# Row-tiled y for all experts, given back by products over 64 rows in two row groups

## The chip, the cores and the metric

One core of a Trainium2 chip runs the whole program in one launch. The metric is the device time of one execution in microseconds (us). Before the change it is 1020.24 us, the median of three runs (1020.12, 1020.24 and 1022.21).

## The reference

The program is one layer of a decoder for 512 prompt tokens and 8 sample tokens of width 1024, all in float32. Three gated branches (short convolution, stick-breaking attention, attention to a memory) are merged, and a mixture of experts is added. Only the last part matters here. A router picks one of 4 groups and then 2 of its 8 experts for each token, with a gate for each. An expert computes

```
h_e = silu(x_norm @ w1[e]) * (x_norm @ w3[e])      # 1024 -> 512
y_e = (h_e @ w2[e]) * gate                         # 512 -> 1024
out[token] = x1[token] + the sum of its two y_e
```

There are 32 experts, each with 2 MB of w1, of w3 and of w2. All 32 are run, one after the other, for the tokens that chose them, up to 64 tokens ("slots") per expert.

## The kernel before

The expert loop begins near 555 us of the span and runs to its end. The weights of expert n go to one of three buffer sets (n modulo 3). SyncE issues their loads in the order of the experts; w1 and w3 go in halves, and each half waits until the products that read its buffer last are done (`up_ps`), w2 waits for `y2_ps`. One queue carries all of it.

The order of TensorE's work is written out by hand in the loop `for n in range(NE)` (from L1579). For expert n it does, in this order: the up and gate products (`up_and_gate`, L1500 and L1501, two column halves of the array side by side); one give-back of an earlier pair of experts (`give`, L1585); four transposes of `up_sb` (`turn_up`); four transposes of the gathered rows of a later pair (`turn_rows`, L836 is the helper of both); a second give-back (L1602); and the down products (`down`, L1561 and L1562), which wait for `act_t` and for the bank that the expert before used (`rest_ok`). Every eighth expert a small group for the 8 sample tokens follows (`give_few`, L1575).

The down products leave y in one PSUM bank (`bank(7)`) as 128 rows of 512: rows 0 to 63 are the 64 slots with the lower 512 columns of y, rows 64 to 127 the same slots with the upper 512. ScalarE first copies 8 rows of each half for the sample tokens (`stash`, L2047). Then it writes y times its gate, rounded to the 4-byte type `fp32r`, which TensorE multiplies in one pass (`top`, L2053). VectorE computes what the rounding left over (`y_rest_out`, L2847), so that rounded part plus remainder is y. Both lie in `y_sets`, of which there are three. For experts 0 to 30 each of these steps is two operations over 64 rows: the rounded lower half goes to rows 0 to 63 of `y_sets[:, 0, :]` and its remainder to rows 64 to 127 of the same; for the upper half it is the other way round in `y_sets[:, 1, :]`. For expert 31 each step is one operation over 128 rows (L2074, L2909): the rounded part of both halves in `[:, 0, :]`, the remainder in `[:, 1, :]`.

`spread` is a 0/1 matrix made by GpSimd (L791): 128 rows (the 64 slots, twice) by 512 prompt tokens. A give-back for 128 tokens multiplies it with `y_sets` and so brings y from slots to tokens. With the layout of experts 0 to 30 one product over 128 rows sums rounded part and remainder for 512 columns, so `give_back` (L1521 to L1526) has two products. For expert 31 `give_last` (L1528 to L1535) has four products over 64 rows, upper and lower rows in turn, into two banks. A `give` covers two experts, 128 tokens and 1024 columns, and there are four for each pair of experts. VectorE adds the result to the running sum `x1` (L2853). After the loop TensorE gives back experts 30 and 31 tile by tile (L1619 to L1639), the token tiles in the order 2, 0, 1, 3; the tiles are stored as they are done.

A last part for experts with more than 64 tokens (`n_extra`) follows in the code and has nothing to do for these inputs.

Of the kernel before, what the change touches and what calls it, by code (L numbers as in the profile page):

```python
# [14 lines left out]
F32 = mybir.dt.float32  # L15
# [3 lines left out]
ALU = mybir.AluOpType  # L19
ACT = mybir.ActivationFunctionType  # L20
# [19 lines left out]
NE = NG * EPG  # L40
# [26 lines left out]
CAP = 64  # L67
# [24 lines left out]
def build(nc, io):  # L92
    ctx = ExitStack()
    with ctx:
        start = -(-nc.sbuf_base // 64) * 64
        at = {}
# [192 lines left out]
        first = route("first", [1])  # L289
# [58 lines left out]
        def bank(b, n=1):  # L348
            return acc_all[:, b * 512:(b + n) * 512]
# [10 lines left out]
        def tok(tt):  # L360
            return slice(tt * P, tt * P + rows(tt))
# [472 lines left out]
        def _(pe):  # L834
# [685 lines left out]

            def give_back(t, hot, y, out, first=True, last=True):  # L1521

                for half in range(2):
                    mm = pe.matmul(bank(out + half), spread[hot][:, tok(t)], y_sets[y][:, half, :], start=first, stop=last,  # L1524
                                   skip_group_check=True)
                return mm  # L1526

            def give_last(t, out):  # L1528
# [147 lines left out]
        def _(act):  # L1676
# [371 lines left out]
                                   scale=slot_gate[at, n:n + 1]).then_inc(few_in, 1)  # L2048

            def top(y, gate):  # L2050
                for half in range(2):
                    at = slice(CAP * half, CAP * (half + 1))
                    act.activation(y_sets[y][at, half, :], bank(7)[at, :], ACT.Copy, scale=gate[at, :]).then_inc(top_ok, 1)  # L2053

            for n in range(NE):
                act.wait_ge(upt_ps, n + 1)
                if n >= 1:
                    act.wait_ge(actt_ok, 3 * n)
                sigmoid_up()
                act.wait_ge(y2_ps, n + 1)  # L2060
                if n == 0:
                    act.wait_ge(ids_ok, 3)
                if n == 2:
                    act.wait_ge(ids_ps, 3)
                if n >= BATCH and n % BATCH == 0:
                    act.wait_ge(few_ps, n // BATCH)
                if 0 < n < NE - 1:
                    stash(n)
                if n >= 3:
                    act.wait_ge(back_ps, PIECES * ((n - 3) // 2 + 1))  # L2070
                if n < NE - 1:
                    top(n % 3, slot_gate[:, n:n + 1])
                else:
                    act.activation(y_sets[n % 3][:, 0, :], bank(7), ACT.Copy, scale=slot_gate[:, n:n + 1]).then_inc(top_ok, 2)  # L2074
                if n == 0:
                    act.wait_ge(pool_step, POOL_CONSTS + 4)
                if n == 0:
                    act.wait_ge(rest_ok, 1)
                    stash(n)
# [24 lines left out]
        def _(dve):  # L2104
# [736 lines left out]
                    dve.tensor_tensor(act_t[:, c, :], gate_h[:, c, :], up[:, c, CAP:P], ALU.mult).then_inc(actt_ok, 1)  # L2841

            def y_rest_out(y, gate, tops):
                for half in range(2):
                    dve.wait_ge(top_ok, tops + half + 1)
                    at, to = slice(CAP * half, CAP * (half + 1)), slice(CAP * (1 - half), CAP * (2 - half))
                    last = dve.scalar_tensor_tensor(out=y_sets[y][to, half, :], in0=bank(7)[at, :], scalar=gate[at, :],  # L2847
                                                    in1=y_sets[y][at, half, :].bitcast(F32), op0=ALU.mult, op1=ALU.subtract)
                last.then_inc(rest_ok, 1)

            def add_back(t, pair):

# [17 lines left out]
            for n in range(NE):  # L2870
                dve.wait_ge(up_ps, 2 * n + 2)
                if n >= 1:
                    dve.wait_ge(upt_ps, n)
                if n == 0:
                    dve.tensor_copy(up_sb[:, :], bank(5)).then_inc(up_ok, 1)
                else:
                    dve.wait_ge(ids_ok, 3)
                    up_out(slot_rs[:, n:n + 1])
                if n == 0:
                    over_first()  # L2880
                dve.wait_ge(sig_ok, n + 1)
                if n >= 1:
                    dve.wait_ge(y2_ps, n)
                act_out(3 * n)
                if n == 0:
                    dve.wait_ge(ids_ps, 2)
                    dve.tensor_copy(slots[:, 1:3, 0:NE], bank(2)[:, 0:2 * NE].rearrange("p (a b) -> p a b", a=2)).then_inc(ids_ok, 1)
                    rows_out(0, 0)
                    over_places()
                    over_blocks()  # L2890
                    rows_out(0, 1)
                    over_rows()
                elif n == 1:
                    rows_out(1, 0)
                    rows_out(1, 1)
                    dve.wait_ge(ids_ps, 3)
                    link(rows_found(PAIRS, EXTRA // 2, bank(0)))
                    dve.tensor_copy(slots[:, :, NE:BLOCKS], bank(0)[:, 0:3 * EXTRA].rearrange("p (a b) -> p a b", a=3)
                                    ).then_inc(over_ok, 1)
                elif n + 2 < NE:  # L2900
                    rows_out(n // 2 + 1, n % 2)
                if n >= 2:
                    added(2 * (n - 2))
                    added(2 * (n - 2) + 1)
                if n < NE - 1:
                    y_rest_out(n % 3, slot_gate[:, n:n + 1], 2 * n)
                else:
                    dve.wait_ge(top_ok, 2 * NE)
                    dve.scalar_tensor_tensor(out=y_sets[n % 3][:, 1, :], in0=bank(7), scalar=slot_gate[:, n:n + 1],  # L2909
                                             in1=y_sets[n % 3][:, 0, :].bitcast(F32), op0=ALU.mult, op1=ALU.subtract  # L2910
                                             ).then_inc(rest_ok, 1)
                if n == 1:
                    link(dve.memset(few_hot[:, :, :], 0.0))
                    dve.wait_ge(pool_step, POOL_CONSTS)
                    for i in range(QUADS):
                        groups = NE // QUADS - (i == QUADS - 1)
                        dve.tensor_tensor(few_hot[COLS * i:COLS * i + NB, 0:groups, :],
                                          bc(few_tok[0:NB, :].unsqueeze(1), [NB, groups, NB]),
                                          bc(slot_tok[0:NB, i:QUADS * groups:QUADS].unsqueeze(2), [NB, groups, NB]), ALU.is_equal
                                          ).then_inc(hot_ok, 1)  # L2920
                    link(dve.tensor_scalar(few_last[:, :], tok_row[:, 0:COLS + NB], 1.0, None, ALU.is_equal))
                    for half in range(2):
                        at = slice(CAP * half, CAP * (half + 1))
                        dve.tensor_scalar(few_last[at, COLS * half:COLS * half + NB], few_tok[at, :], slot_tok[at, NE - 1:NE], None,
                                          ALU.is_equal).then_inc(hot_ok, 1)
                if n >= BATCH and n % BATCH == 0:
                    add_few(n // BATCH - 1)
# [17 lines left out]
            with dve.If(n_extra > 0):  # L2945
                dve.wait_ge(tail_ok, 1)
                dve.sem_inc(back_ok, 1)
                with dve.Fori(0, EXTRA // 2) as i:
                    with dve.If(n_extra > 2 * i):
                        for half in range(2):  # L2950
                            dve.wait_ge(xgt_ps, NE + half + 1 + 2 * i)
                            turned_rows(0, half)
                        for j in range(2):
                            dve.wait_ge(up_ps, 2 * (NE + j + 1) + 4 * i)
                            dve.wait_ge(upt_ps, NE + j + 2 * i)
                            dve.wait_ge(spread_ok, NE + j + 1 + 2 * i)
                            up_out(slot_now[:, j, 2:3])
                            dve.wait_ge(sig_ok, NE + j + 1 + 2 * i)
                            dve.wait_ge(y2_ps, NE + j + 2 * i)
                            act_out(3 * (NE + j) + 6 * i)  # L2960
                            y_rest_out(j, slot_now[:, j, 1:2], 2 * (NE + j) + 4 * i)
                            for t in range(PIECES):
                                dve.wait_ge(back_ps, PIECES * (PAIRS + j) + t + 1 + 2 * PIECES * i)
                                add_back(t, (PIECES * j + t) % 2)
                        dve.wait_ge(back_ok, PIECES * (PAIRS + 2) + 2 * PIECES * i)
                        dve.sem_inc(carried_dve, 1)
                dve.sem_inc(extra_done, 1)
# [57 lines left out]
```

## Time and profile before

| what | value |
|---|---|
| median of three runs | 1020.24 us |
| the profiled execution's own time | 1021.91 us |
| its span, first to last instruction | 1020.0 us |
| busy: PE, PE weight loads, DVE, ACT, POOL | 984.8, 674.3, 582.3, 349.4, 168.4 us |
| L1524, products of `give_back` | 248, 73.6 us |
| L2053, ScalarE's copies of y over 64 rows | 62, 42.4 us |
| L2847, VectorE's remainders over 64 rows | 62, 46.5 us |
| granted TensorE clock, mean | 0.998 of full speed |

PE is TensorE, PEld its weight loads, DVE is VectorE, ACT ScalarE, POOL GpSimd, SP SyncE. The ends of products are modelled in this profile and products are pipelined, so the durations of neighbours overlap; the distance from one start to the next tells more than a duration. The DMA share is the mean busy share of the 16 DMA engines. Times inside the span are counted from its start.

### The profile page before, as it was taken

The page shows a single profiled execution, that of the slowest core. Times are in us where ns is not written, and L with a number is a line of the kernel's source. Part 1 is how long each engine was busy: PE and PEld are TensorE (multiplying, and loading weights), DVE is VectorE, ACT ScalarE, POOL GpSimd, SP SyncE. Part 2 cuts the span into 40 slices and gives each one's busy share as a digit, 9 for nine tenths or more (in the row PEclk, how much of TensorE's full clock was granted, in tenths as well). Part 3 has the DMA queues.
Part 4 walks back from the last instruction along what each step waited for, and adds up shares of the span by engine and source line. Part 5 has one row for each costly group of instructions (what it writes and reads, how often), then busy time and mean ns, then how long its engine had stood idle before and what let it go on. Part 6 is the DMA issues. An engine that isn't in the chain of part 4 may idle for free.

```text
span 1020.0 us, 15627 instructions
## 1 busy us (share of the span) xinstructions
PE 984.8 (97%) x6275; PEld 674.3 (66%) x6275; DVE 582.3 (57%) x1054; ACT 349.4 (34%) x533; POOL 168.4 (17%) x203
## 2 busy tenths in 40 slices
PE   8999999999998999999999999999999998998997
PEld 8999999989887888999685444443444443333343
DVE  7987546787776556443547555444454543443444
ACT  7644332265566544234232212222222112212221
POOL 3000000113417733000001211101111111110111
PEclk9999999999999999999999999999999999999999
DMA  5323621748653411850667999999999999999994
GB/s 212 123 85 107 247 104 42 250 141 314 213 201 114 146 63 62 322 204 16 240 231 289 372 426 428 426 424 426 427 425 425 428 424 427 428 427 425 428 416 175
DMA packets 53918, 282.70 MB, mean 277 GB/s; under 512 B 7862, under 2 KB 8134, under 8 KB 34136
## 3 DMA queue, kind: packets, MB, share of 16 engines
q1 hardware_dynamic: 44120, 255.88, 62.6%
q0 software_dynamic: 7392, 21.09, 6.3%
q10 hardware_dynamic: 2336, 4.74, 1.2%
q8 instruction: 51, 0.84, 0.3%
q14 instruction: 19, 0.16, 0.0%
HBM read 278.28 MB, written 7.51 MB: 280 GB/s over the span
## 4 chain that ended last, share of the span: by engine, by line
PE 59%; SPq 18%; DVE 7%; DMA 6%; POOL 4%; issue 3%; ACT 2%; POOLq 0%; DVEq 0%; ACTq 0%
PE acc_all L869 15%; SPq L569 14%; PE acc_all L1500 11%; PE acc_all L1561 6%; PE acc_all L912 5%; PE acc_all L1078 4%; PE acc_all L1309 4%; PE acc_all L836 4%; PE acc_all L1524 3%; DMA w_c<-in_w 3%; SPq L609 3%; POOL beta L459 2%; DMA w_b<-in_w 2%; POOL vals L711 1%; DMA query<-q_dram 1%
## 5 line engine op out<-in xcount | busy, mean ns | idle before, releaser
L869 PE MATMUL acc_all<-xn_hi,w_hi 128*128 128x260 f32 x640 | 132.4, 288 | 3.2 <-DVE gate_sb L2410 2.6
L869 PE MATMUL acc_all<-xn_hi,w_lo 128*128 128x260 f32 x640 | 128.8, 283 | 0.0
L869 PE MATMUL acc_all<-xn_lo,w_hi 128*128 128x260 f32 x640 | 128.4, 282 | 0.0
L791 POOL TENSOR_SCALAR spread<-tok_row,slots 128x512 fp32r<-128x512 f32 x32 | 50.0, 1567 | 367.6 <-PE acc_all L1524 360.4
L869 PEld LDWEIGHTS acc_all<-xn_hi,w_hi 128*128 128x128 f32 x640 | 99.1, 189 | 9.7 <-DVE gate_sb L2410 4.9
L869 PEld LDWEIGHTS acc_all<-xn_lo,w_hi 128*128 128x128 f32 x640 | 98.6, 188 | 0.0
L869 PEld LDWEIGHTS acc_all<-xn_hi,w_lo 128*128 128x128 f32 x640 | 98.5, 188 | 0.0
L2047 ACT ACTIVATE few<-acc_all,slots 8x512 f32<-8x512 f32 x62 | 42.1, 679 | 144.1 <-PE acc_all L1562 123.8
L2847 DVE SCALAR_TENSOR_TENSOR y_set<-acc_all,slots,y_set 64x512 fp32r<-64x512 f32 x62 | 46.5, 750 | 77.0 <-ACT y_set L2053 76.5
L2832 DVE TENSOR_SCALAR up_sb<-acc_all,slots 128x512 f32<-128x512 f32 x31 | 23.3, 751 | 111.4 <-PE acc_all L1501 111.4
L1500 PE MATMUL acc_all<-w_b,xg_t 128*64 128x512 f32 x176 | 78.4, 594 | 3.5 <-DMA w_b<-in_w 3.5
L2041 ACT ACTIVATE gate_h<-acc_all 128x256 f32<-128x256 f32 x32 | 12.3, 384 | 199.2 <-PE acc_all L836 199.2
L1500 PE MATMUL acc_all<-w_a,xg_t 128*64 128x512 f32 x168 | 74.6, 594 | 5.0 <-DMA w_a<-in_w 5.0
L1501 PE MATMUL acc_all<-w_b,xg_t 128*64 128x512 f32 x176 | 78.4, 594 | 0.0
L1501 PE MATMUL acc_all<-w_a,xg_t 128*64 128x512 f32 x176 | 78.2, 594 | 0.0
L1500 PE MATMUL acc_all<-w_c,xg_t 128*64 128x512 f32 x160 | 71.2, 594 | 5.3 <-DMA w_c<-in_w 5.3
L2853 DVE TENSOR_TENSOR x<-x,acc_all 128x1024 f32<-128x1024 f32 x63 | 74.0, 1213 | 1.0 <-PE acc_all L1533 0.9
L1524 PE MATMUL acc_all<-y_set,spread 128*128 128x512 f32 x248 | 73.6, 417 | 0.0
L1501 PE MATMUL acc_all<-w_c,xg_t 128*64 128x512 f32 x160 | 71.3, 594 | 0.0
L1524 PEld LDWEIGHTS acc_all<-y_set,spread 128*128 128x128 f32 x248 | 41.9, 189 | 30.9 <-issue 25.6
L1500 PEld LDWEIGHTS acc_all<-w_b,xg_t 128*64 128x64 f32 x176 | 23.6, 137 | 55.3 <-issue 46.9
L1500 PEld LDWEIGHTS acc_all<-w_a,xg_t 128*64 128x64 f32 x168 | 22.5, 137 | 54.3 <-issue 48.1
(440 smaller groups left out, 2178.4 us busy)
## 6 DMA issues: line engine op xcount, KB each, us to landing
w_b<-in_w SPq DMA_DIRECT2D x42, 1024.0 KB, 25.1
w_a<-in_w SPq DMA_DIRECT2D x41, 1024.0 KB, 24.2
w_c<-in_w SPq DMA_DIRECT2D x40, 1024.0 KB, 27.5
w_raw<-in_w_in SPq DMA_DIRECT2D x52, 512.0 KB, 3.6
w_a<-in_w SPq DMA_DIRECT2D x10, 2048.0 KB, 25.7
w_b<-in_w SPq DMA_DIRECT2D x10, 2048.0 KB, 27.3
w_c<-in_w SPq DMA_DIRECT2D x10, 2048.0 KB, 28.8
w_br<-in_w_branch SPq DMA_DIRECT2D x24, 256.0 KB, 5.1
```

Of the source, the lines that this page charges most:

```text
L569: sp.dma_start(tiles[j][:, ks, :], dram[e][:, ks, :]).then_inc(w13_ld[j][part], 16)
L791: pool.tensor_scalar(spread[n % 2][:, :], tok_row[:, :], slot_tok[:, n:n + 1], None, ALU.is_equal).then_inc(spread_ok, 1)
L836: return pe.transpose(out, in_, ident[0:k, 0:k])
L869: mm = pe.matmul(out[:, a, :], w[:, slot, k, :], x[:, k, a * HALF_TOK:(a + 1) * HALF_TOK], start=first, stop=last)
L912: mm = pe.matmul(out[:, 0:HALF_TOK], w[wp][:, kk, :], x[xp][:, kk, :], start=first and kk == 0 and s == 0, stop=kk == KH - 1 and s == 2, s ...
L1500: pe.matmul(bank(5)[0:CAP, :], lhs, up_w[:, k, :], start=(k == 0), stop=(k == KD - 1))
L1501: mm = pe.matmul(bank(5)[CAP:P, :], lhs, w3_sb[w][:, k, :], start=(k == 0), stop=(k == KD - 1))
L1524: mm = pe.matmul(bank(out + half), spread[hot][:, tok(t)], y_sets[y][:, half, :], start=first, stop=last, skip_group_check=True)
L1561: pe.matmul(bank(7)[0:CAP, :], act_t[:, c, :], w2_sb[w][:, c, 0:DE], start=(c == 0), stop=(c == CW - 1))
L2047: act.activation(few[n // QUADS % 2][half][strip:strip + NB, :], bank(7)[at, :], ACT.Copy, scale=slot_gate[at, n:n + 1]).then_inc(few_in, 1)
L2847: last = dve.scalar_tensor_tensor(out=y_sets[y][to, half, :], in0=bank(7)[at, :], scalar=gate[at, :], in1=y_sets[y][at, half, :].bitcast(F ...
L2853: dve.tensor_tensor(x1[:, t, :], x1[:, t, :], bank(2 * pair, 2), ALU.add).then_inc(back_ok, 1)
```

## The change

For every expert, ScalarE writes the rounded y in one operation over 128 rows and VectorE the remainder in one operation over 128 rows, in the layout that expert 31 had. `give_back` becomes four products over 64 rows, upper and lower row group in turn, like `give_last`. VectorE waits for ScalarE once per expert, and the counts of that semaphore are adjusted. The part for more than 64 tokens is changed in the same way.

```diff
             def give_back(t, hot, y, out, first=True, last=True):
-                for half in range(2):
-                    mm = pe.matmul(bank(out + half), spread[hot][:, tok(t)], y_sets[y][:, half, :], start=first, stop=last,
-                                   skip_group_check=True)
+                for part in range(2):
+                    for half in range(2):
+                        at = slice(CAP * half, CAP * (half + 1))
+                        mm = pe.matmul(bank(out + half), spread[hot][at, tok(t)], y_sets[y][at, part, :],
+                                       start=first and part == 0, stop=last and part == 1, skip_group_check=True)
                 return mm
...
             def top(y, gate):
-                for half in range(2):
-                    at = slice(CAP * half, CAP * (half + 1))
-                    act.activation(y_sets[y][at, half, :], bank(7)[at, :], ACT.Copy, scale=gate[at, :]).then_inc(top_ok, 1)
+                act.activation(y_sets[y][:, 0, :], bank(7), ACT.Copy, scale=gate).then_inc(top_ok, 1)
...
-                if n < NE - 1:
-                    top(n % 3, slot_gate[:, n:n + 1])
-                else:
-                    act.activation(y_sets[n % 3][:, 0, :], bank(7), ACT.Copy, scale=slot_gate[:, n:n + 1]).then_inc(top_ok, 2)
+                top(n % 3, slot_gate[:, n:n + 1])
...
             def y_rest_out(y, gate, tops):
-                for half in range(2):
-                    dve.wait_ge(top_ok, tops + half + 1)
-                    at, to = slice(CAP * half, CAP * (half + 1)), slice(CAP * (1 - half), CAP * (2 - half))
-                    last = dve.scalar_tensor_tensor(out=y_sets[y][to, half, :], in0=bank(7)[at, :], scalar=gate[at, :],
-                                                    in1=y_sets[y][at, half, :].bitcast(F32), op0=ALU.mult, op1=ALU.subtract)
-                last.then_inc(rest_ok, 1)
+                dve.wait_ge(top_ok, tops + 1)
+                dve.scalar_tensor_tensor(out=y_sets[y][:, 1, :], in0=bank(7), scalar=gate, in1=y_sets[y][:, 0, :].bitcast(F32),
+                                         op0=ALU.mult, op1=ALU.subtract).then_inc(rest_ok, 1)
```

## Rows read from the trace of the kernel before

**Rows 1.** Stretches: length; busy us (count) per engine; clock, DMA share, GB/s.
```profile
580.00:800.00 220.00, 220.00 (x1058) 91.30 (x1056) 107.98 (x211) 49.76 (x80) 32.90 (x24) 1.00 1.01 426
800.00:968.00 168.00, 155.78 (x734) 62.77 (x730) 73.89 (x137) 36.92 (x59) 21.61 (x16) 1.00 1.01 427
```

**Rows 2.** Waits from 590 to 1000 us: who <- whom, us in total, times, longest.
```profile
PE acc_all L1500 <- DMA w_c<-in_w: 5.3, 5, 1.4
```

**Rows 3.** Weight loads of 560 to 580 and 680 to 720: count, KB, us to landing.
```profile
w_b<-in_w SPq DMA_DIRECT2D x4, 1024.0 KB, 9.7
...
w_c<-in_w SPq DMA_DIRECT2D x4, 1024.0 KB, 25.2
```

**Rows 4.** Chain that ended last, in order of time: start, length, what.
```profile
590.85 1.12 PE acc_all L1524 x4
...
617.69 1.12 PE acc_all L1524 x4
...
631.12 1.14 PE acc_all L1524 x4
...
677.92 0.98 PE acc_all L1575 x8
...
981.09 17.21 DMA w_b<-in_w
998.34 0.64 PE acc_all L1500
1000.28 1.12 PE acc_all L1524 x4
```

**Rows 5.** Instructions in order of time, ScalarE, VectorE and TensorE, experts 30 and 31.
```profile
993.57 1.39 ACT L2053 ACTIVATE y_set<-acc_all,slots 64x512 fp32r<-64x512 f32 x2
994.29 1.51 DVE L2847 SCALAR_TENSOR_TENSOR y_set<-acc_all,slots,y_set 64x512 fp32r<-64x512 f32 x2 [2.79 <-ACT y_set L2053]
...
1002.97 0.61 PE L1561 MATMUL acc_all<-w_b,act_t 128*64 128x512 f32 x1 [0.15 <-DVE act_t L2841]
...
1006.71 0.69 ACT L2074 ACTIVATE y_set<-acc_all,slots 128x512 fp32r<-128x512 f32 x1 [4.40 <-PE acc_all L1562]
1007.43 0.75 DVE L2909 SCALAR_TENSOR_TENSOR y_set<-acc_all,slots,y_set 128x512 fp32r<-128x512 f32 x1 [1.44 <-ACT y_set L2074]
```

**Rows 6.** Instructions in order of time, the last give-backs and the last adds.
```profile
1007.53 1.19 PE L1524 MATMUL acc_all<-y_set,spread 128*128 128x512 f32 x4
1008.65 0.73 PE L1533 MATMUL acc_all<-y_set,spread 64*128 64x512 f32 x4
1008.99 0.40 PE L1533 MATMUL acc_all<-y_set,spread 64*128 64x512 f32 x2
1009.32 1.98 PE L1627 MATMUL acc_all<-x,ident 128*128 128x512 f32 x4
...
1012.39 0.63 PE L1524 MATMUL acc_all<-y_set,spread 128*128 128x512 f32 x2
1013.72 2.55 DVE L2853 TENSOR_TENSOR x<-x,acc_all 128x1024 f32<-128x1024 f32 x2 [0.38 <-PE acc_all L1533]
```

**Rows 7.** Instructions in order of time, TensorE, the gives of one expert.
```profile
631.05 1.21 PE L1524 MATMUL acc_all<-y_set,spread 128*128 128x512 f32 x4
631.39 0.62 PE L1524 MATMUL acc_all<-y_set,spread 128*128 128x512 f32 x2
632.09 0.63 PE L836 MATMUL acc_all<-ident,up_sb 128*128 128x128 f32 x4
632.91 1.17 PE L1524 MATMUL acc_all<-y_set,spread 128*128 128x512 f32 x4
634.02 0.64 PE L1561 MATMUL acc_all<-w_c,act_t 128*64 128x512 f32 x1
```

**Rows 8.** Weight loads over 64 rows: all (ns min/median/max), and one group's four.
```profile
L1533 PEld LDWEIGHTS acc_all<-y_set,spread x16: 182/184/186, 1008.6 to 1014.4; 64*128 64x128 f32 x16
...
1008.65 0.30 PEld L1533 LDWEIGHTS acc_all<-y_set,spread 64*128 64x128 f32 x4 [0.36 <-issue]
```

More of the change, by code:

```diff
@@ L2904, in _ @@
                     added(2 * (n - 2) + 1)
[L2905 to L2911, printed above, removed]
+                y_rest_out(n % 3, slot_gate[:, n:n + 1], n)
                 if n == 1:
@@ L2960, in _ @@
                             act_out(3 * (NE + j) + 6 * i)
-                            y_rest_out(j, slot_now[:, j, 1:2], 2 * (NE + j) + 4 * i)
+                            y_rest_out(j, slot_now[:, j, 1:2], NE + j + 2 * i)
                             for t in range(PIECES):
```

## The prediction

> **What bounds the kernel now.** I read the page first: engine shares, the forty slices, the chain that ended last. TensorE (PE) stands at 97% and the DMA engines at 9 tenths or more for the whole second half, so the page leaves open which of the two sets the pace of the expert loop, where all of the change lies. The table by stretches decides it [rows 1]: from 580 to 800 us PE never idles, yet from 800 to 968 it is busy for 155.78 of 168 us, while the DMA engines are full in both (share 1.01, 426 and 427 GB/s). What ends PE's idle time there is a weight transfer [rows 2]. So the transfers are the bound, and PE starts with a lead of full buffers and uses it up. The queue behind them gets deeper and not shallower: a load issued at 573 us takes 9.7 us to land, one issued near 700 us takes 25.2 [rows 3]. A PE that is a little later frees buffers a little later, and the queue has that much in hand.
>
> How much later PE may be comes from the chain [rows 4]. Two successive first give-backs start 13.43 us apart (617.69, 631.12) where nothing is waited for. From the first of expert 2 (590.85) to the first of expert 31 (1000.28) are 29 such steps, 389.5 us, and three steps (experts 8, 16, 24) carry one more small group of 0.98 us: 392.4 us of work in 409.4 us. PE's room is 17.0 us, or 0.59 us per expert. The last weights land at 998.3 (981.09 + 17.21) and PE starts on them at 998.34. Only what comes behind that point can move the end, unless the 17.0 us are used up.
>
> **The change part by part.** *ScalarE.* Of experts 0 to 30 two copies over 64 rows become one over 128 rows. The pair takes 1.39 us; the one over 128 rows that expert 31 already has takes 687 ns [rows 5]. So 31 x 0.70 = 21.7 us of ScalarE go. *VectorE.* Two remainders, 1.51 us the pair, become one of 750 ns, the size that expert 31's has [rows 5]: 31 x 0.76 = 23.6 us go, and one wait per expert. All of this I cost at nothing. For expert 30 the pair ends at 995.80 (994.29 + 1.51), and the first products that need it, the down products of expert 31, start at 1002.97, held there by act_t and not by y [rows 5]. A result 1.5 us earlier is taken up no sooner. Expert 31 itself has the single forms already. No DMA and no GpSimd instruction is moved; the give-backs still count up the same semaphore after their last product.
>
> *TensorE, the products.* 124 give-backs of two products over 128 rows become 124 of four over 64 rows: 248 products and 248 weight loads more. What counts is whether an upper and a lower product run side by side. The trace has four such groups already, the last expert's. Four products start as two pairs: 1008.65, 1008.99, and the next shape at 1009.32 [rows 6]. So one pair costs 0.34 as the first of its shape. A product over 128 rows does exactly the same: 631.05 to 631.39 is 0.34, and the three steps from there to 632.09 are 0.23 each [rows 7]. Pairs at that rhythm would make a give of two experts (four products now, four pairs after) as long as before. What is not shown is a third pair in a row. By the nearest rows a pair costs at least the 0.23 of the full-height product, which streams the same 512 columns, and at most the 0.34 of the first interval. Nothing in the rows lets a pair be shorter than 0.23, so there is no gain below nothing. I take 0.23 for the second and later intervals, because the four weight loads of a group, 0.184 us each, are all over within 0.30 us, so the last two began while the first pair was at work [rows 8].
>
> *TensorE, the shapes.* Now a give and the transposes beside it have one shape, 128 by 128, and weights are fetched ahead across that border. After, rows are cut in two for the give and whole for the transposes. A border between shapes costs 0.33 from the start of the last product (1008.99 to 1009.32) where 0.23 is the rhythm, so 0.10 more, and there are two more borders per expert.
>
> *Per expert.* First give: 0.34 + 0.23 + 0.23 + 0.33 = 1.13, where 631.05 to 632.09 is 1.04: 0.09 more. Border from the transposes to the second give: 0.10 more. Second give: 1.13 where 632.91 to 634.02 is 1.11, since it has a border behind it already: 0.02 more. Sum 0.21 us. Over 29 experts that is 6.1 us of the 17.0, so the transfers still set the pace, and PE reaches the last weights no later. Without that cover, these 6.1 us would stand in the time.
>
> *Behind the last weights.* Expert 31: the first give 0.09 later moves the transposes, the sigmoid and act_t with them; the second give's 0.12 hides behind act_t, which holds the down products for 0.15 us now [rows 5]. So 0.09 us. Then the last give-backs [rows 6]. Four products and the two pairs behind them take 1007.53 to 1009.32, 1.79 us; six pairs in one shape take 0.34 + 4 x 0.23 + 0.33 = 1.59: 0.20 less. The product of the few tokens before 1012.39 gets a border behind it: 0.10 more. From 1012.39 to the start of the last pair of tile 1 it is 0.56 + 0.34 = 0.90 now, and 0.34 + 0.23 + 0.23 = 0.80 after: 0.10 less. So the add of tile 1, at 1013.72, starts 0.20 earlier. Tile 3's products gain more, but its add then stands behind that of tile 1: 1013.52 + 1.22 = 1014.74 instead of 1015.05 (the two adds end at 1016.27 and take 1.22 each at most), so 0.31 less. Together with expert 31: 0.2 us less, with bounds of 0.3 less and, at 0.34 for each interval, 3 more. That upper end: a give is 1.35, the expert costs 0.31 + 0.10 + 0.24 = 0.65, 29 of them 18.9, which is 1.9 over the room; expert 31 adds 0.65, and the tail 0.24 + 0.10 + 0.12 = 0.46.
>
> The profiled execution took 1021.91 us with a span of 1020.0, 1.9 us around it. It is 1.7 us above the median of 1020.24, which one of the three timed runs exceeds by 2.0. The difference of 0.2 applies to either: 1021.7 for that execution, **1020.0 us** for the median.
>
> **The rivals.** *First, slower: the weight loads of later pairs are not hidden.* If the loads of a pair must wait until the products on the same rows have finished, a later interval is 0.19 of load [rows 8] and 0.23 of product, 0.42. A give takes 0.34 + 0.42 + 0.42 + 0.33 = 1.51, an expert 0.47 + 0.10 + 0.40 = 0.97 more. It decides from 0.59 per expert on: 29 x 0.97 = 28.1 is 11.1 over PE's room, PE becomes the bound, and with 0.97 for expert 31 and 0.56 + 0.10 + 0.28 = 0.94 behind it the time is 1033. Against it stand the loads begun under running products in rows 8, and in rows 7 the rhythm of 0.23 of full-height products, each with its own weights of 128 columns. For it: no row shows a third pair. Chance 6%.
> The Trainium skill (TensorE: Matmul & The Clock Gate, The mechanism) says that weight loads overlap running products only where the row group differs, which is this rival. By that rule the time would be the 1033 above; the trace disagrees, as far as two pairs can show it (rows 8), and so would the 0.23 of rows 7.
>
> *Second, slower: the change does not do what it says, and upper and lower products run one after the other in long rows.* Eight products take 0.34 + 6 x 0.23 + 0.33 = 2.05; an expert costs 1.01 + 0.10 + 0.94 = 2.05 more, 59.5 in all, 42.5 over the room; with 2.05 for expert 31 and 1.18 + 0.10 + 0.82 behind it, 1067. The rows of the last expert speak against it in all its groups. Chance 3%.
>
> *Third, faster: the shorter way from the down products to y counts.* It would need a wait that ScalarE or VectorE ends late. Behind the last weights these are act_t's 0.15 and little else, and in the loop all idle time of PE ends on transfers. With the tail's 0.3 and all of the 0.15 the time would be 1019.7; to pass 2 us, the transfers would have to end sooner, and their bytes and rate are the same. Chance of more than 2 us: 4%.
>
> **How the numbers follow.** The forecast has 87% (1018.6 to 1023.2: 0.3 and the spread of the three timed runs below, the 0.34 bound above), the rivals 6, 3 and 4. A measurement of this kernel can tell 0.2% (2.0 us) from no change. Of the forecast's 87% I give 3 to pairs near 0.34, where the time passes 1022.3; so slower is 6 + 3 + 3 = 12%, faster 4%, within 84%. The range of 1018.6 to 1023.6 leaves out the first two rivals and part of the third, some 12%.
>
> **What would show it.** Right: the DMA share from 580 to 960 is still 1.01, the last weights land about 22 us before the end of the span, PE's idle time between 800 and 968 falls from 12 to about 6 us, a first give takes 1.13 us, steps without a wait 13.64 us. ScalarE's copies of y number 32 at 0.69 us and VectorE's remainders 32 at 0.75. Wrong: a step of 14.0 us or more with no idle time of PE left before the last weights (then the pairs do not keep the rhythm, first or second rival), or a last transfer that lands at another time against the start of the loop.

## The result and the profile after

The changed kernel takes 1022.75 us (median of 20 runs, 1021.14 to 1024.98), the kernel before 1021.47 beside it (20 runs, 1019.69 to 1023.66). The ratio is 1.0014, interval 1.0008 to 1.0020: 1.4 us slower, where 0.2 us faster was forecast. The time lies inside the range of the prediction and inside the 0.2% that it called the same, but on the other side of no change.

The loop first: stretches of the kernel after and its waits from 590 to 1001 us, with the columns of [rows 1, 2].

```profile
580.00:800.00 220.00, 219.36 (x1146) 88.48 (x1146) 92.53 (x189) 38.87 (x64) 30.36 (x22) 1.00 1.01 426
800.00:968.00 168.00, 164.43 (x858) 66.62 (x856) 68.46 (x134) 29.15 (x48) 24.14 (x17) 1.00 1.01 426
...
PE acc_all L1500 <- DMA w_c<-in_w: 2.5, 3, 1.2
PE acc_all L1500 <- DMA w_a<-in_w: 1.6, 2, 1.1
PE acc_all L1500 <- DMA w_b<-in_w: 1.1, 2, 0.6
```

The DMA engines are as full as before, and every wait of PE is still one for weights. PE's idle time from 800 to 968 us falls from 12.2 to 3.6 us. PE's instructions of one expert, in order of time (to be read beside [rows 7]), and the loads of PE's weights (PEld) at the first border:

```profile
633.67 1.19 PE L1526 MATMUL acc_all<-y_set,spread 64*128 64x512 f32 x8
634.79 0.75 PE L836 MATMUL acc_all<-ident,up_sb 128*128 128x128 f32 x4
635.91 1.19 PE L1526 MATMUL acc_all<-y_set,spread 64*128 64x512 f32 x8
637.03 0.64 PE L1563 MATMUL acc_all<-w_c,act_t 128*64 128x512 f32 x1
...
634.01 0.42 PEld L1526 LDWEIGHTS acc_all<-y_set,spread 64*128 64x128 f32 x4
634.79 0.56 PEld L836 LDWEIGHTS acc_all<-ident,up_sb 128*128 128x128 f32 x4 [0.36 <-DVE up_sb L2829]
635.91 0.76 PEld L1526 LDWEIGHTS acc_all<-y_set,spread 64*128 64x128 f32 x8 [0.17 <-issue]
```

A give of eight products over 64 rows takes 1.12 us from its start to the next shape, as long as the rhythm of full-height products makes it: the pairs run side by side. The groups of y and the products (busy us, mean ns) of the kernel after:

```profile
L1526 PE MATMUL acc_all<-y_set,spread 64*128 64x512 f32 x496 | 74.4, 417 | 0.0
L2842 DVE SCALAR_TENSOR_TENSOR y_set<-acc_all,slots,y_set 128x512 fp32r<-128x512 f32 x32 | 24.0, 751 | 83.7 <-ACT y_set L2053 83.7
L2053 ACT ACTIVATE y_set<-acc_all,slots 128x512 fp32r<-128x512 f32 x32 | 22.0, 688 | 11.1 <-PE acc_all L1564 10.3
```

Then the end. Instructions in order of time, first the kernel before, then the kernel after: the add of tile 0 and its store (ACT, ACTq) and SyncE's last issue; of after also PE's start on the last weights, the first of the last give-backs and the two last adds.

```profile
1012.00 1.03 ACT L2081 ACTIVATE x<-acc_all 128x1024 f32<-128x1024 f32 x1 [4.61 <-PE acc_all L1533]
1013.36 0.36 ACTq L2098 DMA_DIRECT2D out_y_p<-x  x1
...
1016.68 0.39 SPq L653 DMA_DIRECT2D out_y_s<-x  x1
```

```profile
1000.91 0.64 PE L1500 MATMUL acc_all<-w_b,xg_t 128*64 128x512 f32 x1 [0.50 <-DMA w_b<-in_w]
...
1010.30 1.19 PE L1526 MATMUL acc_all<-y_set,spread 64*128 64x512 f32 x8
...
1014.57 1.03 ACT L2078 ACTIVATE x<-acc_all 128x1024 f32<-128x1024 f32 x1 [4.46 <-PE acc_all L1535]
1015.94 0.37 ACTq L2095 DMA_DIRECT2D out_y_p<-x  x1
1016.29 2.35 DVE L2847 TENSOR_TENSOR x<-x,acc_all 128x1024 f32<-128x1024 f32 x2 [0.38 <-PE acc_all L1535]
1019.51 0.37 SPq L653 DMA_DIRECT2D out_y_s<-x  x1
```

Measured from PE's start on the last weights (called W below), the last add ends at 17.73 (1016.29 + 2.35 - 1000.91), and at 17.93 before [rows 6]: 0.20 less, the size that was forecast (how it came is told where the prediction is answered). Yet the span ends at W + 22.29 (1023.2), and before at W + 21.66 (1020.0). So the last add does not set the end; the stores behind it do.

Two stretches tell where the time went. *Loop* is from SyncE's issue of the second halves of expert 3's w1 and w3 (561.58 us before, 563.02 after; some expectations below call these the loads of expert 2) to W. *End* is from W to the end of the span. Ahead of the loop profiles of one and the same kernel differ by 1 to 2 us, so that spans alone tell little. "Last block" is when the last packet of TensorE's instructions was moved, read from the DMA traffic in slices of 0.25 us; the experiments come to it.

| profile | loop | end | last block at W + |
|---|---|---|---|
| before | 436.76 | 21.66 | 15.5 |
| same_again (before) | 436.52 | 21.43 | 15.0 |
| after | 437.89 | 22.29 | 17.0 |
| after_again (after) | 437.64 | 22.59 | 16.0 |

### The profile page after: what moved, and what is told of

Its sections match the earlier page's. It is cut to its first block, busy times and chain, and to the rows that moved or that the text cites. A ratio compares the mean times of both kernels' runs of the same rounds, so it can differ in the third digit from the quotient of the medians.

```text
span 1023.2 us, 16061 instructions
## 1 busy us (share of the span) xinstructions
PE 996.8 (97%) x6523; PEld 678.6 (66%) x6523; DVE 558.8 (55%) x1023; ACT 328.2 (32%) x502; POOL 164.7 (16%) x203
## 4 chain that ended last, share of the span: by engine, by line
PE 68%; SPq 11%; DVE 7%; DMA 6%; issue 3%; ACT 2%; POOL 2%; DVEq 0%; POOLq 0%; ACTq 0%
PE acc_all L869 16%; PE acc_all L1500 13%; SPq L569 8%; PE acc_all L1563 7%; PE acc_all L912 5%; PE acc_all L836 5%; PE acc_all L1078 5%; PE acc_all L1526 4%; PE acc_all L1309 4%; DMA w_c<-in_w 3%; SPq L609 2%; DMA w_b<-in_w 2%; POOL beta L459 2%; PE acc_all L1185 1%; POOL keep L459 1%
## 5 line engine op out<-in xcount | busy, mean ns | idle before, releaser
L1526 PE MATMUL acc_all<-y_set,spread 64*128 64x512 f32 x496 | 74.4, 417 | 0.0
L2842 DVE SCALAR_TENSOR_TENSOR y_set<-acc_all,slots,y_set 128x512 fp32r<-128x512 f32 x32 | 24.0, 751 | 83.7 <-ACT y_set L2053 83.7
L1526 PEld LDWEIGHTS acc_all<-y_set,spread 64*128 64x128 f32 x496 | 41.9, 184 | 35.9 <-issue 30.3
L2142 DVE TENSOR_TENSOR w_lo<-w_raw,w_hi 128x1024 fp32r<-128x1024 f32 x40 | 50.6, 1267 | 12.5 <-ACT w_hi L1715 12.3
```

Source lines behind the costliest of these rows:

```text
L1526: mm = pe.matmul(bank(out + half), spread[hot][at, tok(t)], y_sets[y][at, part, :], start=first and part == 0, stop=last and part == 1, sk ...
L2142: dve.tensor_tensor(w_lo[:, slot, :, :], w_raw[:, slot, :, :], w_hi[:, slot, :, :].bitcast(F32), ALU.subtract).then_inc(split_lo, 1)
```

## The experiments

The first theories: A, TensorE's slower pace hands buffers back later and delays the loads; B, the loss is made by expert 31 and the tail; C, it is made ahead of the loop; D, it is not the change's.

**The two kernels again.** Both unchanged but for a line that makes no instruction.

> The kernel before once more, instruction for instruction, timed against itself: what the comparison shows where nothing differs. Theories A (pace of TensorE in the loop), B (expert 31 and the end) and C (start) all: 1.0000, between 0.9993 and 1.0007. A value near 1.001 would mean that the differences of the runs so far are of the order of the comparison itself (theory D: the 1.3 us are not the change's).

> The changed kernel once more, instruction for instruction. Theories A, B: 1.0008 to 1.002 again, with the steps of 13.82 us and the idle time of TensorE of about 3.6 us between 800 and 968 again. Theory D: as likely as not within 0.9996 to 1.0008. Its trace gives a second look at each stage: theory A expects 408.5 us or more from the first give to the start on the last weights (407.6 in the kernel before), theory B the same 407.6 and more behind it, theory C neither.

Ratios 0.9997 (0.9988 to 1.0005) and 1.0015 (1.0006 to 1.0025). The loss is the change's, against D, and the table above shows it behind the start of the loop, against C. From the first give of expert 2 (590.67) to W after_again takes 408.44 us, about what A expected (407.56 in the kernel before); pad1 decides on A.

**A slower TensorE, with the products of before.** One or two more products over 128 rows in each give of the loop:

```diff
                     pe.wait_ge(rest_ok, 2 * pair + 2)
+                for _ in range(1 if c < PIECES * (PAIRS - 1) - 2 else 0):   # pad2: range(2 ...)
+                    pe.matmul(bank(2 * (c % 2)), spread[0][:, tok(t)], y_sets[(2 * pair) % 3][:, 0, :], start=True, stop=False,
+                              skip_group_check=True)
```

> The kernel before, with one product more in each give of the loop (the first product of the give once more, written to the same place with the same values), up to expert 30; the last give-backs are untouched. TensorE's step per expert grows by 2 x 0.23 = 0.46 us, a little more than the 0.39 that the changed kernel's steps show (13.43 to 13.82), and still under the 0.59 of room per expert. Theory A (a later TensorE frees buffers later and so delays the last weights, although it has room): 1.0 to 2.0 us slower, ratio 1.001 to 1.002. Theory B (the loss lies in expert 31 and behind the last weights): 0.0 us, ratio 0.9995 to 1.0005. Theory C (the loss lies ahead of the loop, in how the program starts, and has nothing to do with the products): also 0.

> As the run with one product more per give, but with two: 0.92 us more per expert, 0.33 over the room of 0.59. By the sum of the prediction (29 steps, 17.0 us of room) TensorE becomes the bound: 29 x 0.92 - 17.0 = 9.7 us slower, ratio 1.0095; no idle time of TensorE is left before the last weights. If the loads also come later because buffers are freed later (theory A), more than that, 11 to 12 us. Theory B and C: 9.7.

pad2: 1.0107 (1.0091 to 1.0122), 10.9 us more, and PE never idle:

```profile
800.00:968.00 168.00, 168.00 (x802) 74.16 (x801) 75.21 (x139) 36.85 (x59) 24.10 (x17) 1.00 1.01 426
```

Four intervals of 0.23 per expert, 0.92 x 29 = 26.7, less the room of 17.0, give 9.7: the room that the prediction counted is there. pad1: 1.0019 (1.0010 to 1.0028), a ratio that A expected, but PE still has idle time (166.38 of 168 us busy) and the loop takes 436.40 us, not more than before. A slower pace alone costs the loop nothing, which refutes A. pad1's loss is all in its end: 22.91 us, though its last add ends at W + 17.94 as before.

**Less give-back work.** after_norest leaves out the products of the remainders in the loop, before_relief the give-backs of odd experts there:

```diff
-                    mm = give_back(t, j, (2 * pair + j) % 3, 2 * (c % 2), first=(j == 0), last=(j == 1))
+                    mm = give_back(t, j, (2 * pair + j) % 3, 2 * (c % 2), first=(j == 0), last=(j == 1),
+                                   parts=1 if c < PIECES * (PAIRS - 1) - 2 else 2)
...
-                for j in range(2):
+                short = c < PIECES * (PAIRS - 1) - 2
+                for j in range(1 if short else 2):
```

> The changed kernel, with the products of the remainder left out of all gives in the loop up to expert 30 (the result loses that part of the precision); layout, borders between shapes, ScalarE and VectorE as changed, and the gives of expert 31 and the last give-backs with all products. A give shrinks from four pairs to two, so TensorE's step falls from 13.82 to about 12.9 us, below the 13.43 of the kernel before. Theory A: the loss goes, ratio against before 0.999 to 1.0003. Theory B and C: the 1.3 us stay, ratio 1.0008 to 1.002.

> The kernel before, with the give-back of every second expert (the odd ones up to 29) left out, so that a give has two products and not four and that part of the result is missing. TensorE's step falls by 2 x 0.46 = 0.92 us to 12.5. Theory A: the loads are issued earlier, and if lateness costs, earliness should gain or do nothing: ratio 0.998 to 1.000. Theories B, C: 1.000. If it is slower by 0.5 us or more, the pace of TensorE is not what the comparison picks up (theory D).

after_norest 1.0005 (0.9996 to 1.0014), between what A and what B and C expected: loop 436.26, end 22.91. before_relief 1.0004 (0.9994 to 1.0013): loop 436.99, end 21.19. So half the row-tiled products cost the loop nothing, and the long end stays. The lighter loop of before wins nothing either: the transfers bound it.

**The tail alone.** The kernel before, with expert 30 and its four tail give-backs row-tiled:

```diff
-            give_back(2, 0, before, 2, last=False)
-            give_back(0, 0, before, 5, last=False)
+            give_rows(2, 2)    # four products over 64 rows, upper and lower in turn
+            give_rows(0, 5)
...
-                if n < NE - 1:
+                if n < NE - 2:
```

> The kernel before, with only expert 30's y kept row-tiled and given back behind the loop by products over 64 rows; experts 0 to 29 as before. So the last give-backs are those of the changed kernel, and the loop is that of the kernel before. Theory A: by the sum of the prediction the tail alone is worth 0.3 us less, ratio 0.9994 to 1.0001. Theory B, if the loss lies in the last give-backs: 1 us or more slower, ratio 1.0008 to 1.002. Theory C: 0 to 0.3 us less.

1.0009 (1.0000 to 1.0018): loop 436.51, end 22.56, last add at W + 17.54. The add is 0.4 us earlier than before and the end 0.9 us later. SyncE's last issue, 0.26 us later in the kernel after (W + 18.60 instead of 18.34), stands at W + 17.94 here and does not make the long end. What pad1 and tail_only share is no product. It is where TensorE's stream of instructions stands.

**A block of instructions in the drain.** The table of DMA queues on the page has one, q8, that carries TensorE's instructions, in packets of 16 KB: kernel before, then kernel after.

```profile
q8 instruction: 51, 0.84, 0.3%
```

```profile
q8 instruction: 53, 0.87, 0.3%
```

The change adds 248 products and 248 weight loads, which fill two packets. Now the DMA traffic from W + 15.6 to W + 21.6 us, 40 slices of 0.15 us each, while the last three tiles of 512 KB are stored: kernel before, then kernel after.

```profile
GB/s 0 55 355 410 382 437 382 410 410 382 191 82 287 355 410 382 451 382 437 410 410 328 410 382 382 410 410 437 355 382 110 41 27 14 0 0 0 0 0 0
```

```profile
GB/s 0 0 382 382 437 410 382 410 410 382 328 69 246 423 382 355 410 382 410 382 355 55 27 410 437 410 437 410 410 410 410 232 55 41 27 27 27 27 27 0
...
q8 instruction: 1, 0.02, 1.0%
```

Before, the stores run at some 400 GB/s and stop. After, they end in a trail of 27 GB/s, about a sixteenth of the full rate: one DMA engine is still at work when the others have finished. One packet of q8 fell into this stretch, and 1.0% of 16 engines x 6.0 us is 0.96 us of one engine. In the kernel before no packet of q8 falls into it; its last one came at W + 15.5, as the drain begins. That is theory E: an instruction block fetched through a busy DMA engine holds up that engine's share of a transfer. Its rival F: the row-tiled products themselves cost it.

**Moved blocks.** The kernel after with 64, 128 or 256 instructions more at the start, and the kernel before with as many more in the loop as the change adds:

```diff
             pe.wait_ge(consts, 5)
+            for _ in range(128):    # satisfied waits, two to an instruction; 256, 512 in the others
+                pe.wait_ge(consts, 5)
...
+                for _ in range(18 if c < PIECES * (PAIRS - 1) - 2 else 0):    # before_loop512, in give
+                    pe.wait_ge(consts, 5)
```

> The kernel after, with 64 more TensorE instructions (waits that are satisfied already) at the very start; every product is unchanged. It moves the points at which TensorE fetches its next block of instructions (256 instructions of 64 bytes, 16 KB) by a quarter of a block against the work. Theory E (the 1.4 us come from blocks of instructions fetched through full DMA engines, one in the loop and one while the last stores drain): the stretch from the issue of expert 2's first loads to TensorE's start on the last weights (437.7 us in both profiles of the kernel after, 436.5 in the three of unchanged loops) or the stretch from there to the end (22.3 and 22.6 after, 21.2 to 21.7 before) moves by 0.4 us or more. Rival F (the row-tiled products themselves cost it, in the loop by their shapes and behind it by the stores): 437.7 and 22.4 again, ratio 1.0014.

> The kernel after, with 128 more TensorE instructions (satisfied waits) at the start: half a block of instructions of shift. Theory E: one of the two stretches moves by 0.4 us or more against the kernel after, in another way than with 64; if no block is fetched while the last stores drain, the end comes 21.2 to 21.7 us behind the last weights. Rival F: 437.7 and 22.4 again, ratio 1.0014.

> The kernel after, with 256 more TensorE instructions (satisfied waits) at the start: one whole block. The points at which blocks are fetched stay where they are against the work, but the block goes to the next DMA engine in turn, if the engines take turns. Theory E with turns: the loop's stretch (437.7 after) moves by 0.4 us or more, because another engine carries the additional block, while the end stays 22.4 behind the last weights. Theory E without turns, and rival F: both as in the kernel after, 437.7 and 22.4, ratio 1.0014.

> The kernel before, with nine more TensorE instructions (satisfied waits) in each give of the loop, some 520 in all, as many as the change adds; the products are those of the kernel before. The instructions fill 53.5 blocks instead of 51.5, as in the kernel after. Theory E: two more blocks among the loop's transfers, the loop's stretch becomes 437 to 438 us instead of 436.5 to 437.0, the end comes 22.0 or more behind the last weights unless the blocks happen to fall as before, ratio 1.001 to 1.002. Rival F: 436.7 and 21.5, ratio 1.000.

| profile | ratio (interval) | loop | end | last block at W + |
|---|---|---|---|---|
| after_s64 | 1.0034 (1.0022 to 1.0046) | 438.08 | 22.22 | 16.0 |
| after_s128 | 1.0126 (1.0111 to 1.0142) | 436.83 | 22.59 | 20.25 |
| after_s256 | 1.0258 (1.0244 to 1.0272) | 436.87 | 22.39 | 17.0 |
| before_loop512 | 1.0000 (0.9988 to 1.0011) | 437.52 | 21.45 | 15.0 |

The totals of the first three carry time at the start that I had taken for nothing (below), so only their stretches count. The end stayed long, but a block fell into the drain in all three, so it decides nothing. after_s64 moved neither stretch by the 0.4 us that E asked for; both came out as F said. The loop of the others split: the changed kernel's loop takes 436.8 us with the blocks moved by 128 or 256 instructions, and the loop of before 437.5 with 522 instructions more and not one product. So the row-tiled products are neither needed for the longer loop nor sufficient for it, against F. The time of before_loop512 stayed at 1.0000 all the same, where E expected 1.001 or more. What the last weights wait for is to be seen in the bytes moved from the start of the loop to W, and in the 10 us from W on (packets, MB; before, after, before_loop512):

```profile
DMA packets 24091, 184.38 MB, mean 422 GB/s; under 512 B 3570, under 2 KB 3570, under 8 KB 6544
...
DMA packets 123, 0.84 MB, mean 84 GB/s; under 512 B 20, under 2 KB 20, under 8 KB 20
```

```profile
DMA packets 24141, 184.82 MB, mean 422 GB/s; under 512 B 3568, under 2 KB 3568, under 8 KB 6543
...
DMA packets 82, 0.57 MB, mean 57 GB/s; under 512 B 13, under 2 KB 13, under 8 KB 13
```

```profile
DMA packets 24112, 184.69 MB, mean 422 GB/s; under 512 B 3557, under 2 KB 3557, under 8 KB 6527
...
DMA packets 90, 0.61 MB, mean 61 GB/s; under 512 B 15, under 2 KB 15, under 8 KB 15
```

The rate is 422 GB/s in all, and the sum of both stretches is the same within 0.2 MB. But after, 0.44 MB more has been moved when the last weights are complete, and less is left. The engines together are not slower; from this it follows that the transfer of the last weights' last piece is late against the rest, but not on which engine.

**The block in the drain taken away.** TensorE's part for experts with more than 64 tokens is skipped by a branch, here as always for these inputs. Without it TensorE has some 300 instructions less to jump over.

```diff
             pe.wait_ge(over_ok, 1)
-            n_extra = pe.value_load(over_i[0:1, EXTRA:EXTRA + 1], min_val=0, max_val=EXTRA)
-            with pe.If(n_extra > 0):
-                ...
```

after_l128 adds eight satisfied waits to each of the first 32 gives instead, and after_l128_noextra does both.

> The kernel after without TensorE's part for experts with more than 64 tokens, which its branch skips for these inputs: TensorE then runs straight to its end, and the end lies in the block of instructions that it is in already (300 instructions behind the last product are gone). Products, stores and everything in the loop are unchanged. Theory E (a block fetched while the last stores drain holds one DMA engine up): no TensorE block is fetched from 15.5 us behind the last weights on, the stores drain without a trail, and the end comes 21.2 to 21.7 us behind them instead of 22.3 and 22.6; the loop's stretch stays at 437.7; ratio 1.0004. Rival F (the row-tiled tail itself ends later): 22.4 and 437.7, ratio 1.0014.

> The kernel before without the same part of TensorE. Its own block came 15.0 to 15.5 us behind the last weights, ahead of the drain. Theory E and rival F: as the kernel before, 21.2 to 21.7 behind the last weights, 436.6 in the loop, ratio 1.000 within its interval. More than 0.4 us less behind the last weights would show that even the kernel before pays for that block.

> The kernel after with four more TensorE instructions (eight satisfied waits) in each of the first 32 gives, 128 in all: the blocks fall behind them as in the run with 128 at the start, without the time at the start. Theory E: the loop's stretch is below 437.2 us, as there (436.8); the end is 22.6 behind the last weights, as there, since a block falls into the drain again; ratio 1.0004 or so. Rival F: 437.7, 22.4, ratio 1.0014 or more.

> Both of these together: 128 instructions more in the gives, and TensorE's skipped part left out. Theory E: both losses go while every product of the change stays: 436.8 us in the loop, 21.2 to 21.7 behind the last weights, ratio 0.999 to 1.000. Rival F: 437.7, 22.4, ratio 1.0014 or more.

| profile | ratio (interval) | loop | end | block in the drain |
|---|---|---|---|---|
| after_noextra | 0.9997 (0.9988 to 1.0006) | 437.65 | 21.27 | none |
| before_noextra | 1.0003 (0.9994 to 1.0012) | 436.70 | 21.22 | none |
| after_l128 | 1.0018 (1.0009 to 1.0028) | 437.54 | 22.54 | at 16.0 and 20.25 |
| after_l128_noextra | 1.0008 (0.9999 to 1.0017) | 437.63 | 21.17 | none |

after_noextra's traffic in the same stretch of 6.0 us has no trail:

```profile
GB/s 0 137 328 410 382 437 410 437 410 437 164 55 382 382 437 355 410 382 355 410 382 437 437 410 437 410 410 437 382 164 69 14 0 0 0 0 0 0 0 0
```

Every product of the change is in after_noextra, and its end is that of the kernel before. In the sixteen profiles other than pad2's (where PE does not wait for the last weights) the rule has no exception: no packet of q8 in the drain (from W + 15.6 on), 21.2 to 21.7 us (seven profiles); one in it, 22.2 to 22.9 (nine). The end is settled for theory E. before_noextra's 21.22 is 0.2 to 0.4 us below the two profiles of the kernel before, so the block at the start of its drain may cost a part there too; two profiles do not settle it.

The loop is not settled: after_l128 was to bring it below 437.2 and did not, and both runs without the skipped part keep their loops. Counted in the traces, 15 to 17 packets of q8 fall into the loop in seven of the profiles, and it takes 436.3 to 437.0 us; 18 or 19 in seven others, and it takes 437.5 to 438.1. That goes by blocks and not by products: after_norest is in the first group (16), before_loop512 in the second (18). But after_s128 (19, 436.83) and after_s256 (18, 436.87) do not fit.

The Trainium skill (Runtime: NRT & Kernel Launch, Instruction fetch mechanics) says that a sequencer fetches its instructions itself by DMA, in blocks of 16 KiB, at a cost that is mostly hidden, and that a taken branch out of the fetched blocks forces another fetch. The packets agree (0.84 MB / 51 = 16.5 KB), and one packet goes with the branch and the part behind it (53 to 52 after, 51 to 50 before). The cost is not hidden where a fetch meets the last stores: the nine ends with such a packet are 22.6 us on the mean, the seven without 21.3.

**What the times say of the two parts.** The runs form four groups by their profiles; the mean ratios are: neither stretch longer (same_again, before_relief, before_noextra) 1.0001; the end alone (pad1, tail_only, after_norest) 1.0011; the loop alone (before_loop512, after_noextra, after_l128_noextra) 1.0002; both (after, after_again, after_l128) 1.0016. The end is thus worth 1.0 to 1.4 us of the times, as in the profiles. The loop's 1.0 us of the profiles shows as 0.1 to 0.5 us, within the interval of any one of these runs. By these intervals each mean is uncertain by some 0.5 us (an estimate).

## Why the prediction was wrong

- **The bound and the room held.** The transfers set the pace, PE's room of 17.0 us is confirmed by pad2 (9.7 worked out, 10.9 measured), and ScalarE's and VectorE's 45 us were worth nothing, with 32 copies of 0.69 and 32 remainders of 0.75 us.
- **The pairs held.** A give takes 1.12 us (1.13 forecast). The first rival would have made it 1.51; eight loads end within 0.76 us and the products keep their rhythm. The second rival, 2.05, falls with it. The rule that stands beside the first rival (the Trainium skill, TensorE: Matmul & The Clock Gate, The mechanism) is not borne out: loads for a row group whose products run cost no time here.
- **The border was mis-sized.** The step without a wait is 13.81 us (592.23, 606.04, 619.86 and 633.67 are successive first gives), 0.38 more than before, not 0.21. The transposes between the gives take 1.12 (634.79 to 635.91) where 632.09 to 632.91 was 0.82 [rows 7]: 0.30 more, forecast as 0.10. Their first weight load starts with the products, at 634.79 with 0.36 us idle before it, where in the kernel before it stood at 631.97, 0.12 ahead of them; the loads of the second give stand idle for 0.17 us too. It is not the wait for `up_sb` that the row names: VectorE had written that by 634.54. 29 x 0.38 = 11.0 still fits the room, hence 3.6 us of idle time and not 6, so this miss moved no time.
- **"Behind the last weights", the step that failed.** Its 0.20 came (17.93 to 17.73), in part by luck. Expert 31 costs 0.20 and not 0.09: the last give-backs start at W + 9.39 (1010.30), before at W + 9.19 [rows 6]. The two last adds start at W + 15.38 in both kernels, where 0.11 less was forecast, and only take 2.35 us instead of 2.55. Above all, it was priced as if the last add set the end. Three tiles of 512 KB must drain, the first of them tile 0, whose store the change does not move: ACTq issues it at W + 15.02 before and W + 15.03 after. The drain is full from then on, but for a dip of two slices, and a last tile that is ready 0.2 us sooner waits behind the others: after_noextra ends at 21.27, before_noextra at 21.22. The gain was 0.0, not 0.2.
- **"No DMA ... is moved", the step that made the sign wrong.** The prediction counted the kernel's own DMAs. TensorE's instructions are DMA traffic too: 496 more are two more blocks, and in the tail they moved one into the drain of the stores. That is +1.0 us in the profiles (22.29 to 21.27), shown by taking it away: the ratio falls from 1.0014 to 0.9997 (0.9988 to 1.0006), with every product of the change in place. It is no rival that I had named.
- **"PE reaches the last weights no later"** was wrong in the profiles by 1.0 us, in the times by 0.1 to 0.5. The prediction had named this as a sign of being wrong. Instructions alone do it (before_loop512), and it can stay away with every product there (after_s128, after_s256). That the additional blocks sit on the DMA engine that lands last would explain why a count of blocks is not enough, but the profile does not show the engines one by one, and after_s128 and after_s256 also reach the loop 8.5 and 22.5 us late (571.48 and 585.54 for 563.02). This stays open.

## What to carry to other kernels

Where the end of a kernel is a drain of stores, price a change there by when the drain starts and what else uses its DMA engines, not by the last add. Instructions are transfers: twice as many products in a stretch with full DMA engines move and add instruction blocks, and one that meets the last transfers can cost about its whole length (0.96 us of one engine here). A branch over code behind the last product can put such a fetch where it hurts most.

## What the runs showed of the hardware that I had not expected

A wait that is satisfied already costs TensorE time where nothing covers it. With 512 of them ahead of its first transposes (after_s256) TensorE stands still, with nothing to wait for:

```profile
30.53 0.67 PE L836 MATMUL acc_all<-ident,x_in 8*128 8x8 f32 x5 [24.55 <-issue]
```

That is 24.55 / 512 = 48 ns each; with 256 of them (after_s128) the same row has 10.65 us idle before it, 42 ns each. Between the products of the loop they cost far less: in before_loop512 the 36 per expert lengthen a step without a wait from 13.43 to 13.55 us (617.93 to 631.48), 3 ns each.
